# Attention scores of two heads per TensorE group, with merged bias and mask matmuls, in a two-layer decoder trunk

**Trace summary.** One profiled execution on the slowest core, in us unless ns is written; L12 is line 12 of the kernel. 1 busy time (PEld: TensorE's weight loads), 2 busy tenths in 40 slices (PEclk: granted clock), 3 DMA queues, 4 the chain that ended last, 5 costly groups with the idle time before them and its releaser, 6 DMA issues.

```text
span 2005.8 us, 27820 instructions
## 1 busy us (share of the span) xinstructions
PE 1925.1 (96%) x8718; PEld 1538.1 (77%) x8718; DVE 1525.7 (76%) x1629; ACT 1247.4 (62%) x1524; POOL 27.0 (1%) x66
## 2 busy tenths in 40 slices
PE   3999999899998999998899999999999999999997
PEld 2877787788876777786788787887878878788786
DVE  6547686555656556786798888888888888888887
ACT  3446555444444456554677776777777777777775
POOL 1000000000001100000000000000000000000000
PEclk9999999899998999997999999999999999999999
DMA  8754575576765645574699998999989999999893
GB/s 299 256 184 158 189 240 170 180 230 205 225 196 171 212 158 172 188 238 169 223 365 334 343 362 301 368 347 327 362 315 364 352 320 365 315 358 365 306 366 136
DMA packets 267740, 538.16 MB, mean 268 GB/s; under 512 B 19868, under 2 KB 20380, under 8 KB 266664
## 3 DMA queue, kind: packets, MB, share of 16 engines
q1 hardware_dynamic: 267688, 537.49, 77.0%
HBM read 536.38 MB, written 1.05 MB: 268 GB/s over the span
## 4 chain that ended last, share of the span: by engine, by line
PE 94%; DVE 2%; DMA 1%; ACT 1%; issue 1%; SPq 0%; DVEq 0%; ACTq 0%
PE ps L609 27%; PE ps L611 27%; PE ps L610 27%; PE ps L779 2%; PE ps L899 2%; PE ps L857 2%; PE ps L909 1%; PE ps L799 1%; PE ps L628 1%; DMA ada_start<-in_w_ada_dram 1%; PE ps L621 1%; PE ps L712 1%; PE ps L698 1%; DVE h L1312 0%; PE ps L774 0%
## 5 line engine op out<-in xcount | busy, mean ns | idle before, releaser
L1240 DVE TENSOR_TENSOR w_lo<-raw,w_hi 128x1024 fp32r<-128x1024 f32 x580 | 700.4, 1222 | 181.7 <-ACT w_hi L968 173.6
L968 ACT ACTIVATE w_hi<-raw 128x1024 fp32r<-128x1024 f32 x580 | 608.6, 1058 | 257.7 <-PE ps L611 251.0
L1240 DVE TENSOR_TENSOR w_lo<-raw_more,w_hi 128x1024 fp32r<-128x1024 f32 x336 | 400.9, 1222 | 67.0 <-ACT w_hi L968 60.6
L968 ACT ACTIVATE w_hi<-raw_more 128x1024 fp32r<-128x1024 f32 x336 | 350.1, 1061 | 67.7 <-PE ps L611 67.7
L609 PE MATMUL ps<-w_hi,xg_hi 128*128 128x512 f32 x896 | 358.0, 400 | 2.4 <-issue 2.4
L611 PE MATMUL ps<-w_hi,xg_lo 128*128 128x512 f32 x896 | 354.3, 395 | 0.0
L610 PE MATMUL ps<-w_lo,xg_hi 128*128 128x512 f32 x896 | 354.2, 395 | 0.0
L609 PE MATMUL ps<-w_hi,hT_hi 128*128 128x512 f32 x768 | 314.6, 410 | 6.4 <-DVE w_lo L1240 3.4
L611 PE MATMUL ps<-w_hi,hT_lo 128*128 128x512 f32 x768 | 304.3, 396 | 0.0
L610 PE MATMUL ps<-w_lo,hT_hi 128*128 128x512 f32 x768 | 303.9, 396 | 0.0
L609 PE MATMUL ps<-w_hi,aT_hi 128*128 128x512 f32 x560 | 222.0, 396 | 0.8 <-DVE aT_lo L1500 0.8
(11 more groups left out here) (242 smaller groups left out, 1612.4 us busy)
## 6 DMA issues: line engine op xcount, KB each, us to landing
raw<-in_moe_w_gate_dram SPq DMA_DIRECT2D x208, 512.0 KB, 5.8
raw_more<-in_moe_w_down_dram SPq DMA_DIRECT2D x192, 512.0 KB, 5.7
raw_more<-in_moe_w_up_dram SPq DMA_DIRECT2D x128, 512.0 KB, 5.4
raw<-in_w_in_dram SPq DMA_DIRECT2D x120, 512.0 KB, 5.1
raw<-in_moe_w_up_dram SPq DMA_DIRECT2D x96, 512.0 KB, 5.4
ada_piece<-in_w_ada_dram SPq DMA_DIRECT2D x80, 512.0 KB, 3.8
raw<-in_moe_w_down_dram SPq DMA_DIRECT2D x32, 512.0 KB, 5.7
raw<-in_ffn_w_gate_dram SPq DMA_DIRECT2D x28, 512.0 KB, 4.5
```

The source lines that it names most:

```text
L968: go(w_hi[:, const % SPLIT], raw_slot(u)[1], ACT.Copy).then_inc(hi_ready, 1)
L1240: tt(w_lo[:, u[0] % SPLIT], raw_slot(u)[1], w_hi[:, u[0] % SPLIT].bitcast(F32), ALU.subtract).then_inc(lo_ready, 1)
```

**Timings so far.**

- median of 3 runs: 2008.92 us (2008.52 to 2009.58)
- span of the profiled execution, first to last instruction: 2005.8 us
- TensorE matmuls busy: 1925.1 us, 96%
- weight loads busy: 1538.1 us, 77%
- VectorE busy: 1525.7 us, 76%
- ScalarE busy: 1247.4 us, 62%
- GpSimd busy: 27.0 us, 1%
- chain that ended last: TensorE 94%
- granted TensorE clock, mean: 0.981 of full speed

**Reference program.**

```python
# forgetting attention (FoX), 8 heads, cum_f = cumsum(log_f)
logits = einsum('bhtd,bhsd->bhts', q, k) * scale + cum_f[t] - cum_f[s]
logits = where(s_idx <= t_idx, logits, -inf);  p = softmax(logits)
# stick-breaking attention, 8 heads
z = einsum('bhtd,bhsd->bhts', q, k) * scale
log_stay = where(s_idx < t_idx, log_sigmoid(-z), 0)
a = where(s_idx < t_idx, exp(log_sigmoid(z) + tail(log_stay)), 0)
# differential attention with ALiBi, 4 heads of two maps each
l1 = einsum(q1, k1) * scale + bias;  l2 = einsum(q2, k2) * scale + bias
p = softmax(mask(l1)) - lam * softmax(mask(l2))
```

**Modification.** FoX and stick-breaking heads are taken in pairs. A new event `pair` stands at units 13, 16, 19, 22, 26, 29, 32 and 35 and issues the scores of heads k and k+1, into banks 4 and 5. The event `scores` stays in the list for the other engines, but does nothing on TensorE for these heads, and `scores_done` goes up by two at the end of a pair. Within a group, bias and mask come first and whole: one bias matmul of 384 columns per head or map in place of two of 128 and 256, and one mask matmul of 2 x 128 columns (both diagonal blocks, by a broadcast) in place of two. Then come the products in the order: block 1 on rows 0 to 63, block 1 on rows 64 to 127, block 0 on rows 0 to 63, block 0 on rows 64 to 127. Differential heads get the same order with their two maps.

For FoX the stationary operand is now a constant selector `cum_sel` (ones in the two rows of a head), and the bias holds only the part of the keys, minus cum_f[s]; the query's own cum_f[t], the same for a whole row, is left out, which softmax does not see. GpSimd makes eight `cum_sel` blocks among its constants and two pieces of `cum_mov` after `cumT`; its eight `cum_sta` writes per mixer are gone. A pair waits until both banks are read (head k-1 done), and for FoX for both pieces of `cum_mov`.

```diff
-SCORE_AT = [13, 14, 16, 17, 19, 20, 22, 23] + [26, 27, 29, 30, 32, 33, 35, 36] + [39, 42, 45, 48]
+PAIR_AT = [13, 16, 19, 22] + [26, 29, 32, 35]
+SCORE_AT = [at + half for at in PAIR_AT for half in range(2)] + [39, 42, 45, 48]
...
-                own(nc.gpsimd.tensor_scalar(cum_mov[:], cumT[:], pick[:, 1:2], pick[:, 0:1], ALU.mult, ALU.add))
-                for k in range(8):
-
-                    if k >= 2:
-                        pool.wait_ge(scores_done, NH * layer + k - 1)
-                    nc.gpsimd.tensor_scalar(cum_sta[:, k % 2], cumT[:],
-                                            own_rows[:, 0, k:k + 1], own_rows[:, 1, k:k + 1],
-                                            ALU.mult, ALU.add).then_inc(cumsta_ready, 1)
+                nc.gpsimd.tensor_scalar(cum_mov[:, 0:P], cumT[:, 0:P], key_rows[:, 0:1], None, ALU.mult
+                                        ).then_inc(cummov_ready, 1)
+                nc.gpsimd.tensor_scalar(cum_mov[:, P:3 * P], cumT[:], key_rows[:, 0:1], None, ALU.mult
+                                        ).then_inc(cummov_ready, 1)
...
+                for k in range(8):
+                    own(nc.gpsimd.tensor_scalar(cum_sel[:, k], ones[:], own_rows[:, k:k + 1], None, ALU.mult))
...
+                def products(n, chunk, banks):
+
+                    for b in (1, 0):
+                        keys = (b + 1) * P
+                        for half in range(2):
+                            rows = slice(half * HEAD, (half + 1) * HEAD)
+                            last = mm(banks[half][:, b * P:b * P + keys], qkT[rows, n, 0, chunk, b * P:(b + 1) * P],
+                                      qkT[rows, n, 1, chunk, 0:keys], start=False, stop=True, skip_group_check=True)
+                    return last
+
+                def pair_scores(k):
                     branch, hd = HEADS[k]
...
+                    if k:
+                        if HEADS[k - 1][0] == SB:
+                            pe.wait_ge(loga_ready, 8 * layer + k - 8)
                         else:
...
+                            pe.wait_ge(exp_done, heads0 + k)
+                    if k in (0, 8):
                         pe.wait_ge(t_read, uses0 + T_AT[("qkT", branch, 1, 1)] + 1)
                     if branch == FOX:
...
+                        pe.wait_ge(cummov_ready, 2 * layer + 2)
                         pe.wait_ge(mask_ready, layer + 1)
...
+                    banks = [ps[:, 4 + half, 0:3 * P] for half in range(2)]
+                    for half in range(2):
+                        diag = banks[half].rearrange("p (a n) -> p a n", n=P)[:, 0::2]
+                        if branch == FOX:
+                            mm(banks[half], cum_sel[:, hd + half], cum_mov[:], start=True, stop=False,
+                               skip_group_check=True)
+                        mm(diag, ident_r[:], mask_r[:, branch].unsqueeze(1).to_broadcast([P, TILES, P]),
+                           start=branch == SB, stop=False, skip_group_check=True)
+                    products(branch, hd // 2, banks).then_inc(scores_done, 2)
+
+                def diff_scores(k):
...
+                    for m in range(2):
+                        mm(banks[m], slope_r[:, hd], dist_r[:], start=True, stop=False, skip_group_check=True)
+                    products(DIFF % 2, hd, banks).then_inc(scores_done, 1)
```

More of the change, by code:

```diff
@@ L94, in mixer_events @@
         ev += [(e + 3, "evac", 3 * n), (e + 7, "evac", 3 * n + 1), (e + 11, "evac", 3 * n + 2)]
+    for pair, at in enumerate(PAIR_AT):
+        ev.append((at, "pair", 2 * pair))
     for k, at in enumerate(SCORE_AT):
@@ L111, in mixer_events @@
     ev.append((GATE_AT, "gate"))
-    order = {"evac": 0, "gates": 0, "merge": 0, "values": 2, "probsT": 3, "oT": 4, "qkT": 5, "scores": 6}
+    order = {"evac": 0, "gates": 0, "merge": 0, "values": 2, "probsT": 3, "oT": 4, "qkT": 5, "pair": 6, "scores": 6}
     return sorted(ev, key=lambda x: (x[0], order.get(x[1], 1)))
@@ L202, in build @@
         cumT = sb("cumT", [P, SEQ], into=mix)
-        cum_mov = sb("cum_mov", [P, SEQ], F32R, into=mix)
-        cum_sta = sb("cum_sta", [P, 2, SEQ], F32R, into=mix)
+        cum_mov = sb("cum_mov", [P, 3 * P], F32R, into=mix)
+        cum_sel = sb("cum_sel", [P, 8, P], F32R, into=mix)
         cum_split = sb("cum_split", [P, TILES, 16], F32R, into=mix)
-        own_rows = sb("own_rows", [P, 2, 8], into=mix)
-        pick = sb("pick", [P, 2], into=mix)
+        own_rows = sb("own_rows", [P, 8], into=mix)
+        key_rows = sb("key_rows", [P, 1], into=mix)
         dl = sb("dl", [P, 4, HEAD], into=mix)
@@ L265, in build @@
         fpre_ready, fsoft_ready, logf_ready = sem("fpre_ready"), sem("fsoft_ready"), sem("logf_ready")
-        cumrows_ready, cumsta_ready = sem("cumrows_ready"), sem("cumsta_ready")
+        cumrows_ready, cummov_ready = sem("cumrows_ready"), sem("cummov_ready")
         scores_done, max_ready, exp_done, comb_done = (
@@ L549, in _ @@
                 own(nc.gpsimd.memset(cum[:], 0.0))
[L550 to L555, removed]
+                own(nc.gpsimd.memset(key_rows[:], 1.0))
+                own(nc.gpsimd.affine_select(out=key_rows[:], in_=key_rows[:], compare_op=ALU.is_ge, fill=0.0,
                                             base=-16, pattern=[[0, 1]], channel_multiplier=1))
-                own(nc.gpsimd.affine_select(out=pick[:, 1:2], in_=pick[:, 1:2], compare_op=ALU.is_ge, fill=0.0,
+                own(nc.gpsimd.affine_select(out=key_rows[:], in_=key_rows[:], compare_op=ALU.is_ge, fill=0.0,
                                             base=31, pattern=[[0, 1]], channel_multiplier=-1))
-                for a in range(2):
-                    own(nc.gpsimd.tensor_tensor(own_rows[:, a], ident[:, 16 * a:16 * a + 8],
-                                                ident[:, 16 * a + 8:16 * a + 16], ALU.add))
+                own(nc.gpsimd.tensor_tensor(own_rows[:], ident[:, 16:24], ident[:, 24:32], ALU.add))
+                for k in range(8):
+                    own(nc.gpsimd.tensor_scalar(cum_sel[:, k], ones[:], own_rows[:, k:k + 1], None, ALU.mult))
                 for m, op in enumerate((ALU.is_ge, ALU.is_gt)):
@@ L700, in event @@
                         last.then_inc(t_filled, 1)
-                    elif what == "scores":
-                        scores(e[2])
+                    elif what == "pair":
+                        pair_scores(e[2])
+                    elif what == "scores" and HEADS[e[2]][0] == DIFF:
+                        diff_scores(e[2])
                     elif what == "probsT":
@@ L743, in event @@
                         last.then_inc(mT_filled, 1)
-                def scores(k):
-                    branch, hd = HEADS[k]
[L747 to L753, removed]
-                        else:
-                            pe.wait_ge(exp_done, heads0 + last_user + 1)
-                    if k in (0, 8, 16):
+                def products(n, chunk, banks):
[6 more added lines that the diff above has]
+                    return last
@@ L757, in scores @@
+                def pair_scores(k):
+                    branch, hd = HEADS[k]
+                    if k:
+                        if HEADS[k - 1][0] == SB:
+                            pe.wait_ge(loga_ready, 8 * layer + k - 8)
+                        else:
+                            pe.wait_ge(exp_done, heads0 + k)
+                    if k in (0, 8):
                         pe.wait_ge(t_read, uses0 + T_AT[("qkT", branch, 1, 1)] + 1)
                     if branch == FOX:
-                        pe.wait_ge(cumsta_ready, 8 * layer + k + 1)
+                        pe.wait_ge(cummov_ready, 2 * layer + 2)
@@ L760, in scores @@
                         pe.wait_ge(mask_ready, layer + 1)
[L761 to L780, removed]
@@ L781, in scores @@
-                    last.then_inc(scores_done, 1)
+                    banks = [ps[:, 4 + half, 0:3 * P] for half in range(2)]
[6 more added lines that the diff above has]
+                           start=branch == SB, stop=False, skip_group_check=True)
@@ new lines, in pair_scores @@
+                    products(branch, hd // 2, banks).then_inc(scores_done, 2)
+                def diff_scores(k):
+                    hd = HEADS[k][1]
+                    if k == 16:
+                        pe.wait_ge(loga_ready, 8 * layer + 8)
+                        pe.wait_ge(t_read, uses0 + T_AT[("qkT", DIFF, 1, 1)] + 1)
+                    else:
+                        pe.wait_ge(exp_done, heads0 + k)
+                    banks = [ps[:, 4 + m, 0:3 * P] for m in range(2)]
+                    for m in range(2):
+                        mm(banks[m], slope_r[:, hd], dist_r[:], start=True, stop=False, skip_group_check=True)
+                    products(DIFF % 2, hd, banks).then_inc(scores_done, 1)
```

**Outcome.** The kernel now needs 1.8% less time.

The changed kernel takes 1972.7 us, the median of 4 runs (1970.7 to 1976.5), beside 2008.7 us for the kernel before (2008.1 to 2009.6): ratio 0.9823, 95% interval 0.9811 to 0.9835, so 36 us or 1.8% faster. The profiled execution took 1971.0 us, with a span of 1969.3 us.

A forecast was written before the change was run, and what follows sets the result against it. TensorE alone was taken to bound the mixers. Score groups save 40.8 us, new waits cost nothing and GpSimd adds 0.5: 2008.9 - 40.8 + 0.5 = 1968.6, say 1969 us; range 1962 to 1982, a little over 0.8.

The forecast's parts named there:

- What bounds the mixers: In the mixers TensorE alone sets the pace, so what it no longer does there comes off the end.
- The price of a group: TensorE's score groups: savings of 1.70 (FoX), 1.76 (stick-breaking) and 1.64 us (differential), together 5.10, times 8 = 40.8 us.
- The bound without overlap: Upper bound for a group's eight product passes on TensorE if nothing overlaps: 1.51 us.
- The value that I took, 1.07: Lower bound for a group's eight product passes, two 256-column passes covered by overlap of the halves: 1.07 us.
- The sum: Whole-kernel forecast: 2008.9 less 40.8 for the score groups plus 0.5 for GpSimd, 1968.6 us.
- a slow start: The unit behind each score group starts slowly on TensorE, 0.13 us more, counted with every group.
- The new waits: A pair waits for both banks; tightest at stick-breaking unit 35, with 1.8 us left, so it costs nothing.
- Rival 3: Stick-breaking pairs wait if ScalarE's and VectorE's chain grows by over 1.8 us; 7 us if 3 too long, 1976; chance 0.05.
- GpSimd: Eight added selector blocks beside VectorE's normalisation slow it by at most 1.3 us per layer; 0.5 us taken in all.
- No overlap: Half-array product passes queue one after another; only fewer changes and merged matmuls count: 29.7 us saved, 1979 us; chance 0.27.
- A change for the other half: Switching array halves costs 0.19 us, three times in each of 24 groups: 13.7 us more, 1993 us; chance 0.08.
- The clock: Denser half-array work drops TensorE's clock after each of 24 groups, 36 us lost; 2015 us without overlap; chance 0.04, other waits included.

The follow-up runs named there:

- e1: The changed kernel with the second head's or map's products also taken from rows 0 to 63; 2114.1 us, not comparable because one more expert pass ran.
- e6: The changed kernel with both products of rows 0 to 63 ahead of both of rows 64 to 127; 1969.9 us, ratio 0.9807.
- e7: The changed kernel with VectorE's conditioning sums moved out of the stick-breaking stage; 1964.7 us, ratio 0.9790.
- e8: The changed kernel with odd stick-breaking heads' values one unit later, VectorE's sums outside that stage and GpSimd's selectors after the normalisation; 1961.5 us, ratio 0.9766.
- e3: The changed kernel with bias and mask matmuls split again, still all ahead of the paired products; 1974.6 us, ratio 0.9841.
- e9: The kernel before with odd stick-breaking heads' values one unit later and VectorE's sums outside that stage; 2005.6 us, ratio 0.9994.
- e5: The changed kernel run again without edits; 1970.2 us, ratio 0.9815.
- e2: The changed kernel without pairing: each head or map has its own group, with merged bias and mask ahead of its products; 1984.7 us, ratio 0.9897.

**Why the prediction was right, and where it was off.**

**What bounds the mixers** was right. The stages of the score work are 36 us shorter, and so is the kernel.

**The price of a group** was right in kind and too high. The bound without overlap, 1.51 us for the products, was met when the overlap was taken away (e1: 1.50). The value that I took, 1.07, was not a lower bound. I had let the passes start in the program's order, and the weight loads follow one another every 0.11 us. Neither held across the halves: the order doesn't matter (e6), and the loads overlap too (eight within 0.73 us). The block is 0.85 us. A FoX pair thus saves 1.97 us (7.87 us for four) instead of 1.70, a stick-breaking pair 1.80 without waits (e7, e8) instead of 1.76, and a differential head 1.82 (the second, third and fourth of layer 0, each by the units around it) instead of 1.64. Times eight this is 44.7 us instead of 40.8. The block of products alone would have given 0.22 more per group, 46.1. The sum had also counted a slow start as saved behind the second head of a stick-breaking pair. It isn't, since transposes or products of other heads stand there. And it took 1.68 us from head 0 for every FoX head, where six of the eight took 1.76.

**The new waits** were the step that failed: "So the wait costs nothing, with thin cover." It looked only at the pair's own wait, on the last reader of its banks, and there it was right, since no `pair` waits. Rival 3 had the right stage and cause, VectorE's chain of head after head that TensorE outruns, but the wrong waiter. The values product waits for a copy that stands behind this chain. It already had no cover before, and it cost 8.4 us more than before where the sum had 0. 44.7 - 8.4 gives 36.3, beside 36.0 measured.

That 1969 lay within 4 us of 1972.7 is partly luck: the price of the groups was 3.9 us too small, and that made up for half of the waits that the sum had left out.

**GpSimd** was right in size. The eight selectors took 6.35 us in layer 0, 0.79 each, and the constants end at 39.10 instead of 32.77, long before their first reader. Ahead of the first `hT_lo`, VectorE's six steps of the normalisation took 4.49 us together in layer 0 instead of 4.30, and 4.62 instead of 4.47 in layer 1, so 0.3 us in all, beside the 0.5 of the sum. The total effect is below what the runs can tell.

```profile
29.78 6.35 POOL L562 TENSOR_SCALAR cum_sel<-ones,own_rows 128x128 fp32r<-128x128 f32 x8
...
39.10 0.10 POOL L574 MEMSET lam<- 128x8 f32 x1
```

**The rivals.** No overlap (1979) is excluded by e1 and e6. A change for the other half (1993) is excluded by the product block's 0.85 us. The clock did not make the kernel slower. From 196 us on it stood at 1.2 GHz for a stretch (columns as in the earlier trace rows):

```profile
196.20:199.20 3.00, 2.83 (x9) 2.45 (x10) 1.05 (x2) 1.78 (x4) 0.00 (x0) 0.50 0.89 337
```

Big matmuls start 0.43 us apart there (197.71 to 198.13), so some 1.5 us are lost. Around its fall TensorE waited 1.6 us (to 194.59, values) and 0.6 us (to 196.37, transposes). The kernel before has two such stretches in its mixers' score stages, both in layer 1 behind differential heads; the changed kernel has one in each layer, so they nearly cancel in the difference; e7 and e8 have none. What makes the clock fall isn't shown. e3 has the same waits and no such stretch, e7 still has a wait of 1.6 us in each layer and none either, while in the kernel before one begins at 819.4 us with no wait of TensorE listed since 785.3, and in e9 one at 803.8 with none since 782.5. The scatter of the changed kernel (6 us) goes with the mean granted clock of each run: 0.980 in the two runs at 1971 us, 0.979 at 1974.4, 0.976 at 1976.5, and in e5 0.983 at 1967.1 against 0.979 at 1974.0. Where in a run it was lower is known for the profiled ones alone.

**Merged matmuls** were not separated in the prediction. Of the roughly 45 us without waits, merging with one change of row mode on either side is about 20 (e2: its score stages are 21.6 us shorter, 3 of it two stretches of low clock that it lacks, and its own waits take 1.5 more than before). Pairing is the rest, of which side-by-side halves are 15.6 (e1). The splitting of bias and mask itself costs 2 us in the FoX stages and some 4 in all (e3).

On the Trainium skill's rules weighed in the prediction: "TensorE: Matmul & The Clock Gate", Part 3, says that matmuls in different row groups overlap, and the runs agree (0.85 against 1.50 us, first passes 0.006 us apart). It also says that matmuls start in strict program order, and e6 speaks against that across the halves. That page allows a weight load beside a running matmul when the row groups differ; here two loads also run beside each other. "TensorEngine Tiling (Array Packing)", Key Properties, says that changing the mode drains the engine and changing the tile doesn't, and the traces agree with both: 0.19 us for the one, nothing to be seen for the other, since the second half's first pass starts 0.006 us behind the first half's.

**What to carry to other kernels.**

Put matmuls that use half of the array's rows next to each other on both halves, with everything that uses all rows ahead of them: the second half's work was free here, and the order among them didn't matter. Before costing a faster engine, list for every one of its semaphores how long the released work had been ready, also where the profile lists no wait, and compare the distance of starts with that of an unhindered instruction: a product that was held up by 0.2 us, in no list because the matmul ahead was still running, grew into a wait that took a fifth of the gain. When such a wait appears, look at what stands ahead of the releasing instruction in its queue: moving a 1.3 us sum that nobody needed yet, and asking one unit later, took 7 of 9 us of waits away.

**What the hardware showed that I had not expected.**

- Weight loads for the two row halves overlap: eight loads of 0.18 to 0.19 us within 0.73 us, where loads for the same rows follow every 0.11.
- The two halves keep apart orders: with all four passes of one half ahead in the program, the block is 0.86 us instead of 0.85, and the two halves' first passes start 0.014 us apart instead of 0.006.
- A matmul released by VectorE's copy started 0.15 us after the copy's end, in all six waits on line 1434 of the changed kernel and in four places of the kernel before. A distance of 0.15 us is no slack.
